# Attention's probabilities turned by transposing DMAs instead of by TensorE

### What is the reference?

```python
def sink_attention(q, k, v, mask, sinks):
    B, N, Tq = q.shape[:3]
    s = jnp.einsum('bnqkgd,bnjkd->bnkgqj', q.astype(jnp.float32), k.astype(jnp.float32)) * (HEAD_DIM ** -0.5)
    s = jnp.where(mask[None, :, None, None], s, NEG)
    ...
    m = jnp.maximum(s.max(axis=-1), sk)
    p = jnp.exp(s - m[..., None])
    p = p / (p.sum(axis=-1) + jnp.exp(sk - m))[..., None]
    o = jnp.einsum('bnkgqj,bnjkd->bnqkgd', p, v.astype(jnp.float32))
```

### Which lines change?

For the full query blocks of both layers, TensorE's 16 transposes for each block and the two copies out of PSUM are gone. SyncE instead waits for each normalised half and issues one DMA for it that transposes on its way, SBUF to SBUF, from P[i] (128 x 1024, bf16) to PT[i] (128 x 8 x 128). It waits for the block before to have used PT[i]. The exponentials of the next block, which overwrite P[i], wait for the DMA that read it; the values product waits for both DMAs. PT has its 8 blocks in another order, so the values product reads two of them with a stride. The few stores of SyncE's queue in attention are interleaved by step. The same diff carries a switch for the queries (TURN_Q), which is off in both layers. The block "small" is turned by TensorE as before.

```diff
+TURN_P = (True, True)
+TURN_Q = (False, False)
...
+        def by_dma(turn, n):
+
+            return turn[l] and qs[n] != "small"
...
-                            k = par * 4 + kc * 2 + jj
+                            k = par * 4 + jj * 2 + kc
...
-                pe.wait_ge(*at("p_Td", (l, p, n, 0)))
-                pe.wait_ge(*at("p_T", (l, p, n, 1)))
+                pe.wait_ge(*at("p_turned0" if TURN_P[l] else "p_Td", (l, p, n, 0)))
+                pe.wait_ge(*at("p_turned1" if TURN_P[l] else "p_T", (l, p, n, 1)))
...
-                                            PT[i][:, par * 4 + kc * 2:par * 4 + kc * 2 + 2, :], start=(kc == 0),
-                                            stop=(kc == 1))
+                                            PT[i][:, par * 4 + kc:par * 4 + kc + 3:2, :], start=(kc == 0), stop=(kc == 1))
...
-                if inside(t - 3):
+                if inside(t - 3) and not by_dma(TURN_P, pn(t - 3)[1]):
                     pe_ptr(*pn(t - 3))
...
                 if before(p, n):
-                    act.wait_ge(*at("p_tr", (l, *before(p, n), i)))
+                    act.wait_ge(*at("p_turned%d" % i if TURN_P[l] else "p_tr", (l, *before(p, n), i)))
...
-                if inside(t - 3):
+                if inside(t - 3) and not by_dma(TURN_P, pn(t - 3)[1]):
                     act_pT(*pn(t - 3))
...
-                if inside(t - 3):
+                if inside(t - 3) and not by_dma(TURN_P, pn(t - 3)[1]):
                     dve_pT(*pn(t - 3))
...
+            def sp_turn_p(p, n):
+                for i in range(2):
+                    sp.wait_ge(*at("p_norm", (l, p, n, i)))
+                    if before(p, n):
+                        sp.wait_ge(*at("pv_mm", (l, *before(p, n))))
+                    sp.dma_start(out=PT[i][:, :, :], in_=P[i][:, :, :].rearrange("p h n -> p (h n)"),
+                                 transpose=True).then_inc(*up("p_turned%d" % i, (l, p, n, i), 16))
...
+            sp_new_keys(0)
+            for t in range(steps):
+                if l == 0 and t == 9:
+                    sp_gain()
+                if t == len(kvs) + 2:
+                    sp_new_keys(1)
...
+                if inside(t - 3) and by_dma(TURN_P, pn(t - 3)[1]):
+                    sp_turn_p(*pn(t - 3))
```

More of the change, by code:

```diff
@@ L799, in ktr_beside @@
         def ktr_beside(t):
-            return kv_at(t - 1) is not None and inside(t - 2) and qs[pn(t - 2)[1]] != "small"
+            return not TURN_Q[l] and kv_at(t - 1) is not None and inside(t - 2) and qs[pn(t - 2)[1]] != "small"
+        def by_dma(turn, n):
+            return turn[l] and qs[n] != "small"
         def before(p, n):
@@ L901, in pe_scores @@
         def pe_scores(p, n):
-            pe.wait_ge(*at("q_Ts" if qs[n] == "small" else "q_T", (l, p, n)))
+            pe.wait_ge(*at("q_Ts" if qs[n] == "small" else "q_turned" if TURN_Q[l] else "q_T", (l, p, n)))
             if qs[n] == "small":
@@ L1050, in pe_side @@
                     pe_q(*pn(t))
-                if inside(t - 2):
+                if inside(t - 2) and not by_dma(TURN_Q, pn(t - 2)[1]):
                     pe_qtr(*pn(t - 2))
@@ L1286, in dve_q @@
             if p * nq + n >= 2:
-                dve.wait_ge(*at("q_tr", (l, *pn(p * nq + n - 2))))
+                old = pn(p * nq + n - 2)
+                dve.wait_ge(*at("q_turned" if by_dma(TURN_Q, old[1]) else "q_tr", (l, *old)))
             dve_rope((l, "q", p, n), bank[q][0:R, :], qb[(p * nq + n) % 2][0:R, :], 8, R, rope_index("q", b)).then_inc(
@@ L1445, in sp_gain, with sp_turn_q, sp_new_keys @@
                     *up("gain_in", l, 16))
[L1447 to L1454, removed]
+            def sp_turn_q(p, n):
+                sp.wait_ge(*at("q_rope", (l, p, n)))
+                if before(p, n):
+                    sp.wait_ge(*at("s_mm", (l, *before(p, n), 1)))
+                sp.dma_start(out=qT[:, :, :], in_=qb[(p * nq + n) % 2][:, :], transpose=True).then_inc(
+                    *up("q_turned", (l, p, n), 16))
+            def sp_turn_p(p, n):
+                for i in range(2):
+                    sp.wait_ge(*at("p_norm", (l, p, n, i)))
+                    if before(p, n):
+                        sp.wait_ge(*at("pv_mm", (l, *before(p, n))))
+                    sp.dma_start(out=PT[i][:, :, :], in_=P[i][:, :, :].rearrange("p h n -> p (h n)"),
+                                 transpose=True).then_inc(*up("p_turned%d" % i, (l, p, n, i), 16))
+            def sp_new_keys(p):
                 n10, nsm = len(kvs) - 2, len(kvs) - 1
@@ L1464, in sp_side @@
                 sp.dma_start(out=vws_o[l, :, 127, cols], in_=vs_[4:8, :]).then_inc(*up("kv_out", (l, p), 16))
+            sp.wait_ge(*at("h_small", l))
+            if l:
+                all_kept(sp)
+                sp_gain()
+            sp_new_keys(0)
+            for t in range(steps):
+                if l == 0 and t == 9:
+                    sp_gain()
+                if t == len(kvs) + 2:
+                    sp_new_keys(1)
+                if inside(t - 2) and by_dma(TURN_Q, pn(t - 2)[1]):
+                    sp_turn_q(*pn(t - 2))
+                if inside(t - 3) and by_dma(TURN_P, pn(t - 3)[1]):
+                    sp_turn_p(*pn(t - 3))
         pe_side(), act_side(), dve_side(), pool_side(), sp_side()
```

### What did one profiled run look like?

One profiled execution on the slowest core, in us unless ns is written; L12 is line 12 of the kernel. 1 busy time (PEld: TensorE's weight loads), 2 busy tenths in 40 slices (PEclk: granted clock), 3 DMA queues, 4 the chain that ended last, 5 costly groups with the idle time before them and its releaser, 6 DMA issues.

```text
span 3062.0 us, 60276 instructions; the slowest of 8 cores (3051.8 to 3062.0 us)
## 1 busy us (share of the span) xinstructions
PE 2911.9 (95%) x21924; PEld 1829.4 (60%) x21980; DVE 1771.0 (58%) x4519; ACT 936.3 (31%) x2057; POOL 149.5 (5%) x285
## 2 busy tenths in 40 slices
PE   3399999999999999999999999999999999999997
PEld 1255556556666666666665654666666666666664
DVE  0578854755555555555545698657455555555547
ACT  3257850441111111111113588406111111111125
POOL 0000000000000000000000000000000000000000
PEclk7599999999999999999999999999999999999998
DMA  9967789468666575767675811655864434344422
GB/s 236 172 117 119 125 177 190 76 121 146 115 119 105 103 124 100 118 104 131 103 125 124 165 31 24 128 145 103 141 120 83 81 72 82 64 77 83 76 51 111
DMA packets 53310, 343.48 MB, mean 112 GB/s; under 512 B 5624, under 2 KB 10008, under 8 KB 17184
## 3 DMA queue, kind: packets, MB, share of 16 engines
q0 software_dynamic: 40208, 286.64, 54.3%
q1 hardware_dynamic: 12816, 52.99, 5.4%
HBM read 607.30 MB, written 21.01 MB: 205 GB/s over the span
## 4 chain that ended last, share of the span: by engine, by line
PE 86%; DMA 6%; DVE 3%; ACT 2%; issue 2%; another core or an unknown queue 0%; DVEq 0%; POOL 0%; ACTq 0%; SPq 0%; POOLq 0%
PE P L1823 21%; PE P L1811 21%; PE P L1773 17%; PE P L1518 6%; PE P L1007 4%; DMA ring<-w_all 4%; PE P L873 4%; PE P L1794 3%; PE P L731 3%; PE P L325 2%; PE P L839 1%; DMA gmv<-ggf 1%; DMA xT<-x_keep 1%; PE P L955 1%; ACT Pr L1102 1%
## 5 line engine op out<-in xcount | busy, mean ns | idle before, releaser
L1486 DVE SCALAR_TENSOR_TENSOR xT<-P,modT,xT 128x386 f32<-128x386 f32 (+3 forms) x1152 | 676.2, 594 | 521.4 <-PE P L1773 374.6
L1477 ACT ACTIVATE c<-P,table_s 128x386 f32<-128x386 f32 (+2 forms) x264 | 172.4, 654 | 1209.4 <-PE P L1811 1208.5
L1773 PE MATMUL P<-gT,ring 128*128 128x386 bf16 (+1 forms) x2784 | 487.7, 317 | 0.0
L1823 PE MATMUL P<-hT,ring 128*128 128x386 bf16 (+1 forms) x2928 | 480.0, 319 | 2.1 <-DVE c L1924 2.1
L1811 PE MATMUL P<-hT,ring 128*128 128x388 bf16 (+1 forms) x2928 | 480.8, 318 | 0.0
L1823 PEld LDWEIGHTS P<-hT,ring 128*128 128x128 bf16 x2928 | 286.3, 98 | 169.7 <-issue 4.2
L1811 PEld LDWEIGHTS P<-hT,ring 128*128 128x128 bf16 x2928 | 283.8, 98 | 164.7
L1773 PEld LDWEIGHTS P<-gT,ring 128*128 128x128 bf16 x2784 | 270.6, 97 | 160.4
L1933 DVE TENSOR_TENSOR gT<-c,P 128x386 bf16<-128x386 f32 (+1 forms) x264 | 140.9, 534 | 372.3 <-PE P L1823 342.9
L296 POOL DMA_DIRECT2D ring<-w_all x211 | 112.0, 532 | 2098.3 <-PE P L1823 1106.9
L1811 PE MATMUL P<-hT,far 128*128 128x388 bf16 (+1 forms) x1296 | 213.1, 318 | 0.0
(11 more groups left out here) (203 smaller groups left out, 3111.1 us busy)
## 6 DMA issues: line engine op xcount, KB each, us to landing
ring<-w_all POOLq DMA_DIRECT2D x211, 1024.0 KB, 13.4
far<-w_all POOLq DMA_DIRECT2D x52, 1024.0 KB, 11.9
xT<-x SPq DMA_DIRECT2D x4, 2320.0 KB, 44.1
away<-w_all POOLq DMA_DIRECT2D x9, 1024.0 KB, 16.6
xT<-x SPq DMA_DIRECT2D x2, 4060.0 KB, 21.7
y<-yb SPq DMA_DIRECT2D x8, 772.0 KB, 3.4
x_keep<-xT SPq DMA_DIRECT2D x4, 1288.0 KB, 7.1
xT<-x_keep SPq DMA_DIRECT2D x1, 3605.0 KB, 31.1
```

Source lines behind the costliest of these rows:

```text
L1477: act.activation(out=r[:, 0:p], in_=bank[at_bank["gate", fc, ti]][:, 0:p], func=AF.Identity, bias=tab("cb", l * 44 + fc, l * 44 + fc + 1), ...
L1486: ins = dve.scalar_tensor_tensor(out=xT[:, m, xc(a):xc(a) + p], in0=bank[b][:, 0:p], scalar=modT[:, l, gate + m, 0:1], in1=xT[:, m, xc(a): ...
L1773: ins = pe.matmul(bank[b][:, 0:z - a], v[:, k, (m % 8) * 128:(m % 8 + 1) * 128], gT[g % 2][:, k, fw(a):fw(z)], start=(k == 0), stop=(k == 3))
L1823: ins = pe.matmul(bank[b][:, 0:z - a], v[:, 16 + k, :], hT[:, k, hc(a):hc(z)], start=(k == 0), stop=(k == NCH - 1))
```

### How fast was the old version?

| | before |
|---|---|
| time, median of 3 runs | 3066.08 us (3064.37 to 3066.11) |
| profiled execution: time / span of its slowest core | 3063.17 us / 3062.0 us |
| PE busy | 2911.9 us (95%) |
| DVE busy | 1771.0 us (58%) |
| ACT busy | 936.3 us (31%) |
| DMA queue of GpSimd (q0) / of SyncE (q1), share of 16 engines | 54.3% / 5.4% |
| chain that ended last | PE 86%, DMA 6%, DVE 3%, ACT 2% |

### What happened to the run time?

Slower: a run takes 3.7% more time than it did.

With both layers turned by DMA the kernel takes 3183.05 us (median of 4 runs, 3166.25 to 3185.24) against 3066.1 us: a ratio of 1.0371, 95% interval 1.0327 to 1.0416. It is 117 us slower. In some executions of every kernel here the four cores of one die show a lower granted clock and take longer; such executions, and such dies, are left out of every comparison. The spans of the eight cores, which lay within 10 us of each other (3051.8 to 3062.0 us), now spread over 50 us (3133.7 to 3184.2 us), and the slowest one sets the time. PT<-Pr is a turn. All rows of the kernel after are of core 3, the slowest. L1467 is the turning DMA, L881 the query projection, L994 the values product, L1109 the exponentials, L300 the load of a weight slab on GpSimd's queue.

What follows compares the result with a forecast made beforehand. The prediction took TensorE to bound both layers' attention: 3066 us, minus 36 us of removed transposes, plus 12 us for hold-ups in layer 0, gave 3042 us, with a range of 3026 to 3125 us.

Steps and rivals of the forecast that it cites:

- What bounds the kernel, and what is removed: Both layers' attention: TensorE bounds, busy 252 and 251.6 of 260 us; 34 blocks' transposes at 1.06 us leave, 36 us.
- The turn's time: Each block's two transposing DMAs: 256 KB take about 4 us, estimated from a plain 512 KB load's 8.0 us, and fit.
- 5.8 us of slack: Exponentials' wait for their buffer: about 5.8 us left for the second half's DMA, with steps 1.06 us shorter.
- The term for layer 0: Layer 0's attention, DMA engines at 0.71: 0.5 MB more per step sometimes holds up slabs or turns; 12 of 19 us lost.
- the 19 that it should have gained: Layer 0's attention: 19 us gained from removing the transposes of its 18 blocks, before 12 us are taken off.
- Layer 1: Layer 1's attention, DMA engines in use 0.37 of the time: the whole 16 x 1.06 = 17 us gained.
- The way to the other side: Both layers: turns of about 9 us delay exponentials some 3 us in 34 blocks, 3132 us; chance of slower 0.43.

### Why was the prediction wrong?

**The main cause.** The turning DMAs share the 16 DMA engines with the weight loads. A turn issued with no load under way lands in 3.1 us (never over 5.3); of the 125 issued beside two or more loads, 105 took over 10 us, up to 47.7. Each half of the probabilities has one buffer on either side, so such a turn stops ScalarE and then TensorE: four steps of layer 0 grew by 13.0 to 31.5 us each, 88 us together in the cores' median. With the loads of layer 0 made small, the first 16 steps took 179.4 us with the turns and 194.7 with TensorE's transposes, so the turns by themselves are fast enough for the single buffers. With the turns in layer 1 alone, letting four of its loads wait for a turn, with nothing else changed, took 13 us off the mean span of the cores (3077.6 to 3064.5 us; the kernel before has 3059.4).

**What bounds the kernel, and what is removed: right in layer 0, half right in layer 1.** The prediction had TensorE as the limit in both attentions, with 1.06 us less in each of 34 blocks. Undisturbed steps of layer 0 went from 12.3 to 11.3 us. Those of layer 1 became only 0.2 to 0.9 us shorter, about 0.5 in the mean: TensorE there waits 0.5 us a step for VectorE's rotated queries and up to 0.8 for ScalarE's copy of them. So even without a stall layer 1 had, as an estimate from 16 blocks of 0.5 us, some 8 us to give, and not 17.

**The turn's time: right alone, and used where it does not hold.** The prediction took about 4 us from one plain load of 512 KB on the same queue and set it against 5.8 us of slack. Alone the turn takes 3.1 us. But a head pair's last query projection releases two loads at once, and in those steps the turns took 14.7 to 47.7 us in layer 0 and 10.9 to 16.3 in layer 1. Even a plain copy of the same bytes in rows of 2 KB took 10.7 us in the median beside two or more loads. The kernel before could have warned of it. These are small DMAs of its layer 0, the first being the load that the 4 us came from (count, KB, median us to landing):

```profile
gain_t<-gain SPq DMA_DIRECT2D x1, 512.0 KB, 8.0
wraw<-wsT SPq DMA_DIRECT2D x1, 512.0 KB, 14.2
cK<-ckT POOLq DMA_DIRECT2D x2, 128.0 KB, 13.7
```

The load of 8.0 us was issued beside one weight load. The other of its size and queue ran among several and took 14.2 us, and loads of half a turn's size, on the weights' own queue, took 10.0 and 17.3.

**The term for layer 0: mis-sized, and this is the step that failed.** The prediction took off 12 us for slabs or turns held up now and then. Measured, layer 0's attention went from 208.8 to 289.0 us. It lost 80 us and the 19 that it should have gained, so the term is 99 us and not 12. On the slowest core attention of layer 0 alone grew by 117 us.

**Layer 1: wrong.** The prediction gave it the full 17 us because its DMA engines were in use for only 0.37 of the time. It went from 174.1 to 191.2 us; turns there and nowhere else made the kernel 1.0067 times as long. The mean share says nothing of a stall: no load was under way at 208 of its 256 turns, and two or three were at the other 48, which fall in three of its steps.

**The way to the other side: right in kind, wrong in shape.** It had the exponentials wait for a turn of 9 us, 3 us in each of 34 blocks, and came to 3132 us, 66 us slower. It was 117 us, and they came from a few long waits: on the slowest core ScalarE waited 120.5 us in 12 pieces and TensorE 100.5 us in 6. The prediction gave slower 0.43, yet ended its range at 3125 us, short of its own 3132.

**What also came back: the clock.** The removed transposes were 36 us of TensorE's work, yet on core 3, the slowest, its busy time fell only from 2913.6 to 2900.7 us: 23 us were given back as slower work. In a stalled stretch of 45 us the granted clock was 0.70, and after it eight matmuls that take 1.9 us at the full 2.4 GHz took 3.57, which is the lower level of 1.2 GHz. From 180 to 3020 us that core's TensorE was busy for 39 us at the lower level, and for 3 in the kernel before; half of that, 18 of the 23 us, is the clock's. The prediction had no term for it.

**Why beside loads.** Plain copies of the same bytes between the same tiles made the kernel 3089.4 us in rows of 2 KB and 3122.8 us in pieces of 256 B; transposing made it 3183. So three parts count: a further stream beside the loads (24 us), its small packets (33 us) and the transposing (60 us), each good to 10 or 20 us. The Trainium skill, "DMA: Bandwidth & Descriptors", section "Queues, rings and completion order", says that each DMA engine goes round between the queues that have work, one packet at a time, and that a packet there holds 9 to 17 descriptors as a rule. By that rule a stream of many small packets loses most beside one of large packets; the order of the two plain copies agrees. Whether the trace's records of 256 B are such packets or parts of them, no run shows. As an estimate from the page of the profile, if they are: the loads' queue spent 50.1% of 16 engines' 3184.2 us on 40,208 packets, 0.63 us each, and a turn has 1,056 / 16 = 66 packets for each engine, so one load packet ahead of each would make 42 us, close to the longest pieces (41.0 and 44.4 us). But two or three loads have only some 8 packets each for an engine, so going round cannot fill that time. What the packets' records show in its place is single packets that stand: beside two or more loads 7,007 of the turns' packets took over 200 ns (median of all 18 ns) and 336 load packets took 4 to 14 us. With plain copies in the same number of packets of the same size there were none of either there. Why the transposing makes packets stand stays open.

### What carries over to other kernels?

A DMA that replaces engine work on the critical path has to be priced beside the other DMAs that are under way in the step in which it runs, by the worst step and not by a median landing or the stretch's mean DMA share; look where several loads are released at once, and at the slowest small DMA that is already there. If such a turn is used, let the bulk loads be issued just after it has landed, one at a time: that took back 13 of 18 us here. More buffers for the turn's tiles, enough to last through the longest landing, are another way that no run tried. And count the clock: idle time on TensorE costs a second time in the slower matmuls that follow.

### What did the hardware show that was not expected?

- The loads suffer too. Of the three loads issued on core 3 from 255.9 to 266.1 us two landed after 8.5 and 13.9 us, near the median of 13.4 of the kernel before, but the third, issued after both turns, took 34.6. The engines were busy for 0.91 of the time at 79 GB/s; in the 44 us before, they were for 0.98 at 141 GB/s. The load line in that window:

```profile
DMA to landing us min/median/max: 8.5/13.9/34.6
```

- Two loads are more than twice as bad as one. Beside one load a turn took 5.4 us in the median (11.5 at most), beside two 14.7 (47.7 at most).
- SyncE is held as well: issuing a transposing DMA takes 1.2 us (a plain copy 0.46 us), and up to 20 us when the turn before it is stalled.
- A turn of 256 KB that lands in 3.1 us moves 85 GB/s, its fixed part included. The Trainium skill, "DMA: Bandwidth & Descriptors", section "Latency and other measured facts", has 261 GB/s for transposing DMAs with a non-contiguous middle dimension, and about 350 to 400 for the contiguous case. At a size this small no run here comes near either, and beside loads the 256 KB took up to 47.7 us, 5.5 GB/s.
